# Products by blocks of weights: 128 stationary columns at once, or twice 64

**Trace summary.** The page is one execution under the profiler, slowest core; times in us unless marked ns, Lnnn a source line. Parts: engine busy times, 40 slices in busy tenths (PEclk is TensorE's granted clock), DMA queues, the critical chain, the costliest instruction groups (busy, mean ns, idle before and its releaser), DMA issues.

```text
span 391.5 us, 13521 instructions; the slowest of 8 cores (382.7 to 391.5 us)
## 1 busy us (share of the span) xinstructions
PE 328.1 (84%) x6072; PEld 302.6 (77%) x6072; DVE 167.1 (43%) x401; ACT 133.1 (34%) x300; POOL 92.0 (23%) x113
## 2 busy tenths in 40 slices
PE   8899999997988689999997889697676866666892
PEld 3889998896867579888997889675665866666892
DVE  2579969767572527333734234621333100100104
ACT  3555686766952444124442204041121000000002
POOL 2000000048999999551000001500000000000000
PEclk9999999999999999999999989699989888989998
DMA  7999330339985535630899999929999999999000
GB/s 162 295 299 311 119 107 2 111 109 259 316 290 158 168 139 190 214 110 2 262 302 337 339 358 355 323 95 285 327 314 325 339 343 338 334 333 284 10 5 30
DMA packets 16553, 88.10 MB, mean 225 GB/s; under 512 B 4432, under 2 KB 4944, under 8 KB 6512
## 3 DMA queue, kind: packets, MB, share of 16 engines
q1 hardware_dynamic: 16496, 87.24, 68.2%
HBM read 85.99 MB, written 1.24 MB: 223 GB/s over the span
## 4 chain that ended last, share of the span: by engine, by line
PE 73%; issue 14%; DVE 6%; ACT 4%; DMA 3%; SPq 0%; ACTq 0%; DVEq 0%
PE bank L747 30%; PE bank L776 20%; PE bank L912 13%; PE bank L737 8%; DMA x<-xT 3%; DVE ring_lo L1682 2%; ACT keys_by_token L1483 1%; ACT w_hi L1415 1%; PE bank L963 1%; DVE values L1726 1%; DVE state L1992 1%; PE bank L787 0%; DVE rms_root L1998 0%; PE bank L1031 0%; ACT L1654 0%
## 5 line engine op out<-in xcount | busy, mean ns | idle before, releaser
L747 PE MATMUL bank<-hidden,ring 128*64 128x72 f32 x1024 | 36.6, 236 | 8.0 <-issue 8.0
L747 PEld LDWEIGHTS bank<-hidden,ring 128*64 128x64 f32 x1024 | 35.8, 146 | 8.6 <-issue 8.6
L747 PE MATMUL bank<-h,ring 128*64 128x72 f32 x768 | 29.3, 241 | 13.1 <-issue 13.1
L747 PEld LDWEIGHTS bank<-h,ring 128*64 128x64 f32 x768 | 28.3, 151 | 13.9 <-issue 13.9
L776 PE MATMUL bank<-x_hi,w_hi 128*128 128x260 f32 x128 | 37.5, 293 | 1.1 <-DVE x_lo L1691 1.1
L776 PE MATMUL bank<-x_hi,ring_lo 128*128 128x260 f32 x128 | 36.2, 283 | 0.0
L776 PE MATMUL bank<-x_lo,w_hi 128*128 128x260 f32 x128 | 36.1, 282 | 0.0
L637 POOL TENSOR_TENSOR conv_out<-conv_out,conv_tap 128x408 f32<-128x408 f32 x30 | 34.5, 1151 | 2.4
L1415 ACT ACTIVATE w_hi<-ring 128x1024 fp32r<-128x1024 f32 x22 | 22.8, 1053 | 34.7 <-PE bank L776 28.8
L1682 DVE TENSOR_TENSOR ring_lo<-ring,w_hi 128x1024 fp32r<-128x1024 f32 x19 | 26.6, 1419 | 12.3 <-ACT w_hi L1415 12.2
L1645 ACT ACTIVATE h_and_squares<-h_and_squares 128x288 f32<-128x288 f32 x2 | 0.9, 442 | 87.3 <-DVE h_and_squares L2073 87.3
(11 more groups left out here) (308 smaller groups left out, 706.0 us busy)
## 6 DMA issues: line engine op xcount, KB each, us to landing
ring<-w SPq DMA_DIRECT2D x75, 1024.0 KB, 13.1
x<-xT SPq DMA_DIRECT2D x4, 520.0 KB, 11.0
ring<-w SPq DMA_DIRECT2D x4, 256.0 KB, 8.8
mem<-memT SPq DMA_DIRECT2D x1, 1024.0 KB, 11.5
cache_k<-kT SPq DMA_DIRECT2D x1, 1024.0 KB, 17.0
cache_v<-v SPq DMA_DIRECT2D x1, 1024.0 KB, 18.0
consts<-cst SPq DMA_DIRECT2D x1, 412.0 KB, 9.5
y<-y SPq DMA_DIRECT2D x2, 144.0 KB, 1.8
```

What stands on the lines that cost most here:

```text
L747: ins = T.matmul(out[j // 4][half_rows(c), (j % 4) * P:(j % 4) * P + n], lhsT=w[:, j * P + CHUNK * c:j * P + CHUNK * (c + 1)], rhs=moving, ...
```

**Timings so far.**

| what | us |
|---|---|
| median of 3 executions (391.38 to 394.07) | 392.6 |
| the profiled execution | 393.27 |
| its span, slowest core | 391.5 |
| TensorE matmul busy | 328.1 (84%) |
| VectorE busy | 167.1 (43%) |
| ScalarE busy | 133.1 (34%) |
| GpSimd busy | 92.0 (23%) |
| share of the weights' DMA queue of the engines' span | 68.2% |

**Computes.**

```python
proj = x @ p['w_in']                     # glu | q,k,v | out gate | beta | decay | gates a, b
...
br_a = cv @ p['w_conv_out']
...
br_b = o.reshape(B, L, DN_V).astype(x.dtype) @ p['w_dn_out']
mixed = jax.nn.sigmoid(g_a) * br_a + jax.nn.sigmoid(g_b) * br_b
h = layer_norm(DEEPNORM_ALPHA * x + mixed @ p['w_o'], p['ln1_g'], p['ln1_b'])
xq = (h @ p['w_xq']).reshape(B, L, X_HEADS, X_HEAD_DIM)
...   # softmax attention over 256 memory tokens
xo = jnp.einsum('bhlm,bmhd->blhd', pr, mem_v.astype(h.dtype)).reshape(B, L, D_MODEL) @ p['w_xo']
h = layer_norm(DEEPNORM_ALPHA * h + xo, p['ln2_g'], p['ln2_b'])
ff = jnp.square(jax.nn.relu(h @ p['w_ff1'])) @ p['w_ff2']
y = layer_norm(DEEPNORM_ALPHA * h + ff, p['ln3_g'], p['ln3_b'])
```

**Change tried.** Both functions make one product for each 128x128 block of weights, with 128 stationary columns and all 128 output partitions, in place of two with 64. The order of the blocks, the moving operands, the waits and the signals stay.

```diff
                 for kb in range(KB):
                     ready(kb)
-                    for c in range(2):
-                        ins = T.matmul(out[half_rows(c), j * P + a:j * P + n], lhsT=w[:, kb, half_rows(c)], rhs=rhs(kb)[:, a:n],
-                                       start=(kb == 0), stop=(kb == KB - 1))
+                    ins = T.matmul(out[:, j * P + a:j * P + n], lhsT=w[:, kb], rhs=rhs(kb)[:, a:n], start=(kb == 0), stop=(kb == KB - 1))
...
         def block(out, w, moving, j, start, stop):
 
-            n = moving.shape[1]
-            for c in range(2):
-                ins = T.matmul(out[j // 4][half_rows(c), (j % 4) * P:(j % 4) * P + n], lhsT=w[:, j * P + CHUNK * c:j * P + CHUNK * (c + 1)],
-                               rhs=moving, start=(start and j % 4 == 0), stop=(stop and j % 4 == 3))
-            return ins
+            return T.matmul(out[j // 4][:, (j % 4) * P:(j % 4) * P + moving.shape[1]], lhsT=w[:, tile_cols(j)], rhs=moving,
+                            start=(start and j % 4 == 0), stop=(stop and j % 4 == 3))
```

**Effect.** The edit cost 9.6% of the run time.

The changed kernel takes 429.28 us (median of 4 executions, 428.9 to 429.58), beside it the kernel before 391.99 us (389.94 to 394.07). The ratio is 1.096, with a 95% interval of 1.088 to 1.103: slower by 9.6%, inside the forecast range of 406 to 439 us.

A forecast was written before the change was run, and what follows sets the result against it. Weight arrival by DMA limited the late part before; with dearer 128-column instructions (110 ns) TensorE becomes the limit. Terms of +13, +7 and +9 us make +29 us: 421 us, range 406 to 439, slower by over 1% at 0.91.

The forecast's parts named there:

- would take 110 ns: Products of `block`: an instruction with 128 stationary and 72 moving columns takes 110 ns, so 220 ns a block, not 130.
- +13 us for the feed-forward part: From 282 us to the end: 32 weight slots take 113 us in place of 99, so +13 us.
- +7 from 202 to 282 us: Between 202 and 282 us: 256 blocks take 56 us in place of 50 for products and waits, about +7.
- TensorE did become the limit: From 282 us on: the wait for weights by DMA vanishes and TensorE sets the pace, 3.5 us a slot.
- The part before 197 us: 192 blocks from 144 to 220 ns, 64 wider ones perhaps 35 ns more: 17 us, half swallowed by waits, +9.
- the half clock would vanish: From 282 us on: the partly halved clock after idle waits, 5.80 us for two slots against 4.16, goes away.
- its upper end, 439: Top of the range 406 to 439 us; at 120 ns per instruction the sum gives about 440 us.
- The rival that would have ended at 391 us: Load hides behind 72 moving columns: 65 ns an instruction, 130 a block, DMA paces the middle; no separate chance given.

**Why the prediction was right, and what it missed.**

**The main cause is as forecast: a 128x128 block of float32 weights costs 223 ns as one product and 130 ns as two, since the two halves of the array load and run side by side.** The forecast took from eight instructions with only 4 moving columns (101 ns each) and sixteen with 144 (140 ns) that one with 128 stationary and 72 moving columns would take 110 ns. It takes 111.6 (976 in 108.94 us), where before 126 of those with 64 columns took 4.16 us, 33 ns each. A block is two of the first or four of the second, as the trace shows each product as two instructions. Two runs show why. With halves kept, but all lower ones of a slice issued before the upper ones, a block took 205 ns: the small shape alone isn't cheap, alternating the sides is. With the moving columns cut from 72 to 36 an instruction at full clock still took 107 ns, and with 102 in place of 72 the gates' took 122 in place of 121: in this range the stationary columns set its length, not the stream of the moving ones.

The Trainium skill, "TensorE: Matmul & The Clock Gate", section LDWEIGHTS, puts a load at the number of columns divided by 1.2, in ns, which would be 107 ns for 128 and 53 for 64. The traces agree to within a few per cent: 107 to 112 ns, and 51 to 52 on one side; only the eight with 4 moving columns, at 101 ns, lie a little lower. And the Trainium skill, "TensorEngine Tiling (Array Packing)", section Key Properties, has it that different tiles can load and multiply in parallel, which is what the alternating order shows.

**The sum over the stages: +13 us for the feed-forward part was forecast and 14.6 measured; +7 from 202 to 282 us, 4.5 measured.** In the second of these the products by weights with their waits went from 50.3 to 57.2 us, which is the forecast's +7; what the sum had left out is that the keys', values' and memory products between them went from 18.1 to 16.0 us. TensorE did become the limit in both, and its waits for weights went from 14% of the chain to 2%. With all products after the gates put back to halves, the part after the delta rule took 187.5 us, on another chip, against 189.3 before the change, so this loss lies where the forecast put it.

**The part before 197 us was forecast at +9 (17 us more work, half of it swallowed by waits) and came to +16.9 on the slowest cores. This is the step that missed: it had no term for the clock.** The dearer products net of the waits came to 5.9 us, as a core of the changed kernel without disturbance shows (first product after the delta rule at 208.06 against 202.17 us on the same core before; 4.3 to 12.3 us on the five such cores, so +9 was fair for them). The other 11.0 us are a clock at 1.2 GHz from about 156 to 177 us, on three of the eight cores. The forecast spoke of the clock for the feed-forward part only, where it said that the half clock would vanish, and there it did: 1.00 from 310 to 400 us, where before the stretches behind a wait had 0.71. But in the early part a longer one came, where TensorE wasn't idle at all. It isn't there when the gates are computed in halves. It isn't there either when the gates' products keep their 128 stationary columns and stream 102 columns in place of 72: that kernel does more work and took 420.9 us, where the changed kernel took 429.1 on the same chip. So the small products of the delta rule alone don't bring it, nor does chance (of 32 spans of cores none is above 419.6 us with 102 columns, and 14 are at 425.8 or more with 72): it comes with the gates' products by 128 stationary and few moving columns. The Trainium skill, "TensorE: Matmul & The Clock Gate", Part 1 on the clock gate, has throttled as the default and activity as what releases it. By the profile's rows TensorE was busy throughout at the lower level here, 19.40 of 19.40 us, and with 36 moving columns 208.00 of 208.00 us, so a busy row does not vouch for the clock.

So of the 36.0 us between the profiled spans 25 are the dearer products, net of the waits and half clock that went, and 11 are the new half clock. In the kernel's time the clock's price is 8.2 us, as without it the slowest core is another one (419.6 us at most in place of 427 to 428). The forecast of 421 us is, by its terms, that of the kernel without the clock's part, and the run with wider gates, at 420.9, is that kernel. That the range held the measured time is in part luck: its upper end, 439, stood for an instruction of 120 ns, and not for a clock.

The rival that would have ended at 391 us, with an instruction at 65 ns as its load hides behind the stream, is refuted by the same 111.6 ns.

What stays open: what limits the alternating halves to 33 ns an instruction, 65 ns for each side, when one side alone takes one every 51 to 52; and why some cores lose the clock and others, with the same instructions, don't.

**What to carry to other kernels.**

With few moving columns, look at the price of loading weights before the number of instructions: two products of 64 stationary columns to different halves of the output partitions, issued in turn, took 130 ns where one of 128 took 223, with 72 moving columns, and the gain was in the alternation (205 ns without it). A TensorE that is busy all the time can still be at half clock, as with 128 stationary and 36 or 72 moving columns here: read the granted clock of such a stretch core by core. Where the time is that of the slowest core, something that befalls a few cores only is paid in full.

**What the runs showed of the hardware.**

- Fewer moving columns made the kernel slower, and more made it faster: 36 in place of 72 in `block` gave 571.6 us in place of 429, with 208 us on end at 1.2 GHz; 102 in place of 72 in the gates gave 420.9 in place of 429.1.
- At either clock an instruction with 128 stationary and 36 moving columns takes the same number of periods, worked out from its times: 107 ns at 2.4 GHz and 213 ns at 1.2 GHz are both about 256.
- Chips differ in the kernel before (392.0, 404.4 and 396.3 us) and not in the changed one (429.3 and 429.1 us, on two of them). With everything after the gates in halves, on the chip with 404.4, the granted clock of core 4 was 0.81, neither 1 nor 0.5, in each of seven stretches read from 306 us on, two of them:
```profile
334.00:339.00 5.00, 4.70 (x125) 0.81 0.99 338
...
375.30:396.70 21.40, 21.40 (x575) 0.81 0.08 18
```
The Trainium skill, "TensorE: Matmul & The Clock Gate", tells in its Part 1 on the clock gate of a peak-current limit that takes a whole die to 13/16 of the clock, 0.8125, once three of its cores run dense matmuls; the 0.81 agrees, and so does that it is one die. That it is what made the kernel before slower on that chip is likely but not shown, as there is no trace of that kernel from there.
